# Rotary tables turned on chip from 40 short rows, and the product keys moved to SyncE's queue

## The chip, the cores and the metric

The kernel runs on 8 cores of one Trainium2 chip. Every core runs the same program on inputs that differ in two small tensors. The metric is device microseconds of the slowest core, as a median over runs. The cores exchange nothing: each computes 32 of the 256 tokens, and works out the keys and values of all 256 for itself.

## The reference

One decoder block in float32, batch 1, 256 tokens, width 1024:

```
mod = silu(c) @ w_ada + b_ada                      # six rows of 1024: shift, scale, gate, twice
h = rmsnorm(x, norm_mix_g) * (1 + sc_m) + sh_m
qa, ka, va, qi, ki, wi, qr, kr, vr, gr = split(h @ w_in)
qa, ka, qi, ki = rotate(..., inv_freq of 64)        # rotary positions, 32 frequencies
qr, kr = rotate(..., inv_freq of 128)               # 64 other frequencies
att = sparse_attention(qa, ka, va, index(qi, ki, wi))   # top 64 keys per query
ret = swish(gr) * groupnorm(retention(qr, kr, vr))
x = x + gt_m * (concat(att, ret) @ w_out)
h = rmsnorm(x, norm_ffn_g) * (1 + sc_f) + sh_f
q = h @ w_pq;  scores = q . sub_keys                # 8 heads, 2 x 128 keys, top 16 pairs
x = x + gt_f * sum_k gate_k * gelu(u_emb[e_k] . h) * v_emb[e_k]
out = rmsnorm(x, norm_final_g)
```

rotate takes position t and frequency f and turns each pair (x1, x2) by cos(t f) and sin(t f).

## The kernel before

There is no planner: each engine has its own hand-written stream of instructions, tied by semaphores, and the order is the order of the code.

**Weights.** All large weights come as 50 units of 1 MB (128 x 2048 float32) on SyncE's queue into a ring of 14 slots (ring0 to ring13). Unit n waits until unit n - 14 is used (counted by units_used when TensorE uses it, by mod_units_used when VectorE does). The order is in STREAM: modulation SC_M, SH_M (units 0 to 7), projections qi, ka (8 to 11), modulation GT_M, then qa, va, kr, modulation SC_F, qr, vr (28, 29), modulation SH_F (30 to 33), gr (34, 35), out (36 to 39), pq of quad 0 (40 to 43), pq of quad 1 (44 to 47), gate (48, 49). Behind unit 7 stands the load of tab, the rotary table in the core's own order of keys (128 partitions x 384: cos and sin of 32 and of 64 frequencies, two blocks of 128 keys). ScalarE issues xT at the start and, once gr is projected, the 1 MB of product keys (keys, which lie where h was). GpSimd loads rows (the bias and gain rows), the columns and kiwi, and later issues 32 gathers of 1 MB each, one expert per token and head slot, into the same ring, and at last the four pieces of gate_tail. Its first gather waits for eid, the numbers of the first 8 experts.

**Start.** VectorE makes index masks from iotas (ident, same_token, token_row), then multiplies the SC_M and SH_M units with c (L499), normalizes and modulates h (L521 and, on ScalarE, L378). TensorE meanwhile spreads the gain rows (L770) and picks each core's own rows out of tab with the 0/1 matrix token_row (L879, result own_tab).

**Middle.** TensorE projects ki (L885), wi (L889), transposes ki (L893), then qi, ka and so on (L830 for own tokens, L840 for all). VectorE rotates with tab or own_tab (L530 to L533). After out (L1006) and the second norm, each quad of heads is projected (L1039), transposed, scored against keys (L1052), and VectorE takes the top values and names the experts (L661 to L689).

**End.** VectorE dots each gathered row with h (L737), ScalarE takes gelu, TensorE adds the weighted v rows (L1077); the rest of the gate follows (L775, L778) and the final norm.

Of the kernel before, what the change touches and what calls it, by code (L numbers as in the profile page):

```python
# [62 lines left out]
for _part in STREAM:  # L63
    FIRST_UNIT[_part] = len(USER)
    for _ in range(UNITS_OF[_part[0]]):
# [15 lines left out]

FFN_GAIN_ROW = N_MOD * G
FIN_GAIN_ROW = FFN_GAIN_ROW + G
N_ROWS = FIN_GAIN_ROW + G


OWN = dict(c=(0, 8), half=(8, 10), quarter=(10, 14), row=(14, 15), token_of=(15, 16), token=(16, 17), decay=(17, 18),
           own_row=(18, 19), first=(19, 20), first_back=(20, 21))
OWN_W = 21
TAB = dict(att=(0, 128), ret=(128, 384))  # L90
TAB_W = 384
OWN_TAB = dict(att=(0, 64), ret=(64, 192))
KIWI = ATT_D + ATT_H


def build(nc, own_in, xT, stream, gate_tail, keys_in, rows_in, cols_in, kiwi_in, tables, experts, out):
    with ExitStack() as ctx:
# [11 lines left out]
        key_pos, key_later = sb("key_pos", T), sb("key_later", T)  # L109
        token_row = sb("token_row", P)  # L110
        causal, decay, distance = sb("causal", T), sb("decay", T), sb("distance", T)
        tab, own_tab = sb("tab", TAB_W), sb("own_tab", 192)
        rows = sb("rows", DQ)
# [29 lines left out]

        squares = part(KC, T)
        rot_key = part(TC, 512, again=True)
        rot_a, rot_b = part(512), part(512)
# [42 lines left out]

        def tb(name):  # L190
            return tab[:, TAB[name][0]:TAB[name][1]]

        def own_tb(name):
            return own_tab[:, OWN_TAB[name][0]:OWN_TAB[name][1]]

# [25 lines left out]

        MEAN, GAINS, C_ROW, X_OWN, OWN_ROWS = 7, 2, (0, 1), 3, 0
        MOD = {GT_M: 0, SC_F: 1, SH_F: 3}
# [15 lines left out]
        own_loaded, x_loaded = sem("own_loaded"), sem("x_loaded")  # L239
        counted, ident_ready, token_rows_ready = sem("counted"), sem("ident_ready"), sem("token_rows_ready")  # L240
        distance_ready, decay_exp = sem("distance_ready"), sem("decay_exp")
        x_own_ready, x_own_copied = sem("x_own_ready"), sem("x_own_copied")
        own_tab_ready, own_tab_copied = sem("own_tab_ready"), sem("own_tab_copied")
        rows_cleared, rows_loaded, cols_loaded = sem("rows_cleared"), sem("rows_loaded"), sem("cols_loaded")
        kiwi_loaded, tab_loaded = sem("kiwi_loaded"), sem("tab_loaded")
        keys_loaded = sem("keys_loaded")
# [56 lines left out]
        @block.sync  # L303
        def _(sp):
            sp.dma_start(own[:], own_in).then_inc(own_loaded, 16)
            for n in range(N_UNITS):
                if n >= RING:

                    sp.wait_ge(*used(n - RING))
                if n == FIRST_UNIT["in", "qi"]:  # L310
                    sp.dma_start(tab[:], tables).then_inc(tab_loaded, 16)
                sp.dma_start(unit(n)[:], stream[n, :, 0:UNIT]).then_inc(slot_loaded[n % RING], 16)
            sp.wait_ge(out_ready, 1)
            sp.dma_start(out[:, 0:P], result[:, 0:P]).then_inc(stored, 16)
            sp.wait_ge(stored, 32)
# [37 lines left out]
        def _(e):  # L353
# [105 lines left out]
        def _(e):  # L459
# [63 lines left out]

            def rotate(out, source, cos_sin, n, w, done, count=1):
# [3 lines left out]
                cos = cos_sin[:, None, None, 0:w].to_broadcast([P, n, 2, w])  # L528
                sin = cos_sin[:, None, None, w:2 * w].to_broadcast([P, n, 2, w])
# [13 lines left out]

            e.wait_ge(tab_loaded, 16)

            e.wait_ge(ki_ready, 1)
            for c in range(TC):
                rotate(pairs(ki2[:, c, :], 2, 32),
                       pairs(ps[:, KI, ATT_D * c:ATT_D * c + ATT_D], 1, 32).to_broadcast([P, 2, 2, 32]),
                       tb("att")[:, 64 * c:64 * c + 64], 2, 32, ki_rotated, c + 1)  # L550
            e.wait_ge(wi_ready, 1)
# [3 lines left out]
            def rotate_query(w):  # L555
                e.wait_ge(*made(("in", w)))
                n = P // RET_D if w == "qr" else P // ATT_D
                rotate(pairs(q_rot[w][:], n, 64 // n), pairs(ps[:, Q[w], 0:P], n, 64 // n),
                       own_tb("ret" if w == "qr" else "att"), n, 64 // n, q_rotated[w])

# [8 lines left out]
            def rotate_keys(w, n, width):  # L569
                e.wait_ge(*made(("in", w)))  # L570
                for c in range(TC):
                    table = tb("att" if w == "ka" else "ret")
                    rotate(pairs(rot_key[:, c, :], n, width), pairs(ps[:, KEYS[c], :], n, width),
                           table[:, 2 * width * c:2 * width * c + 2 * width], n, width, k_rotated[w], c + 1)

            e.wait_ge(own_tab_copied, 1)
            rotate_query("qi")
# [182 lines left out]
        def _(e):  # L760
# [19 lines left out]
            def open_gate():  # L780
# [11 lines left out]
                for dq in range(G):  # L792
                    bias = ident[:, G * GT_F + dq:G * GT_F + dq + 1]
                    gate_front(bias, dq, rows[:, 0:FRONT], start=False, stop=False)
# [87 lines left out]
            e.wait_ge(kiwi_loaded, 16)  # L882
            for k in range(KC):
# [209 lines left out]
def _tables():  # L1093
# [4 lines left out]

    def cos_sin(inv):
        ang = t[:, None] * inv[None, :]  # L1100
        return np.concatenate([np.cos(ang), np.sin(ang)], axis=1).astype(np.float32)

    def keys(cs):
        return cs.reshape(TC, P, -1).transpose(1, 0, 2).reshape(P, -1)

    def seen_from(core, cs):

        return keys(cs[_key_order(core)])

    cs_att, cs_ret = cos_sin(att), cos_sin(ret)  # L1110
    log_g = np.log(1.0 - 2.0 ** (-5.0 - np.arange(RET_H, dtype=np.float64)))
# [3 lines left out]
    for core in range(CORES):  # L1115
        first = TO * core
        out.append(np.concatenate([*same, first + p[:, None] % TO, -log_g[p // TO, None],
                                   p[:, None] + P * (TC - 1) - OTHERS, np.full((P, 1), first),
                                   np.full((P, 1), first - OTHERS)], axis=1).astype(np.float32))
    return out, [np.concatenate([seen_from(core, cs_att), seen_from(core, cs_ret)], axis=1) for core in range(CORES)]  # L1120

# [61 lines left out]
```

## Time and profile before

| | us |
|---|---|
| median of 3 runs | 282.73 (282.44 to 284.14) |
| profiled execution | 285.61 |
| slowest span in it (core 2) | 283.5 |
| other spans in it | 277.6 to 281.9 |
| TensorE busy, core 2 | 180.9 (64%) |
| VectorE busy, core 2 | 156.2 (55%) |
| moved by DMA, core 2 | 91.08 MB, mean 321 GB/s |

The time of an execution is that of the slowest core and has some microseconds around its span. The page of the profile is that of core 2. A share of busy time is a mean over stages with different limits, so the table only says that no compute engine is busy throughout.

### The profile page before, as it was taken

The numbers are of one execution on the slowest core, as the hardware profiler recorded it, in microseconds if no ns is written. First come the engines' busy times: TensorE is split into PE (matmuls) and PEld (weight loads), VectorE is DVE, ScalarE is ACT, GpSimd is POOL, SyncE is SP. The second block draws the span as 40 slices with busy tenths as digits, with TensorE's granted clock in tenths as the row PEclk, the third lists the DMA queues.
The fourth block names the chain that finished last, engine by engine and source line by source line (L and its number), as shares of the span: only waits on it lengthen the run. The fifth ranks groups of instructions, "written<-read, shape, count | busy, mean of one in ns | idle before, by whom it ended". The sixth has DMA issues, their size and how long they took to land.

```text
span 283.5 us, 3411 instructions; the slowest of 8 cores (277.6 to 283.5 us)
## 1 busy us (share of the span) xinstructions
PE 180.9 (64%) x1330; PEld 91.0 (32%) x1330; DVE 156.2 (55%) x393; ACT 37.6 (13%) x93; POOL 41.9 (15%) x47
## 2 busy tenths in 40 slices
PE   0770069999699999999966884346343333334954
PEld 0640036445344344645634451111000000000733
DVE  2469963059980294990332099496644544554444
ACT  2430030000100400101411230201000000000020
POOL 3000000000000000000000037537544332000120
PEclk9985557888668888888886888555555555555897
DMA  6999999999999999999999959999999999999990
GB/s 161 322 325 344 339 347 338 346 342 343 348 350 319 332 340 342 335 338 347 325 346 349 338 187 302 304 332 336 335 351 342 348 347 333 341 353 342 314 339 30
DMA packets 13295, 91.08 MB, mean 321 GB/s; under 512 B 1664, under 2 KB 2064, under 8 KB 2528
## 3 DMA queue, kind: packets, MB, share of 16 engines
q1 hardware_dynamic: 7632, 52.71, 54.4%
q0 software_dynamic: 5216, 36.01, 37.7%
q10 hardware_dynamic: 432, 2.16, 2.6%
q8 instruction: 10, 0.16, 0.2%
q14 instruction: 5, 0.04, 0.1%
HBM read 90.74 MB, written 0.13 MB: 321 GB/s over the span
## 4 chain that ended last, share of the span: by engine, by line
PE 40%; DMA 29%; DVE 23%; issue 3%; ACT 3%; another core or an unknown queue 1%; POOL 1%; DVEq 0%; POOLq 0%; ACTq 0%
DMA ring<-experts,eid 24%; PE ps L840 22%; DVE ring L499 8%; DMA ring<-gate_tail 4%; PE ps L830 2%; PE ps L885 2%; PE ps L848 2%; PE ps L1039 2%; DMA own<-own_in 2%; PE ps L867 2%; PE ps L1006 2%; PE ps L853 1%; PE ps L1026 1%; PE ps L1077 1%; PE ps L775 1%
## 5 line engine op out<-in xcount | busy, mean ns | idle before, releaser
L840 PE MATMUL ps<-ring,h 128*128 128x512 f32 x128 | 70.6, 719 | 0.0
L334 POOL DMA_INDIRECT ring<-experts,eid x32 | 36.4, 1137 | 196.7 <-DVE eid L689 163.3
L1077 PE MATMUL ps<-ring,lhs 128*32 128x256 f32 x256 | 32.8, 600 | 48.2 <-DVE lhs L728 48.2
L737 DVE CUSTOM_DVE_ANT_0 shared<-ring,shared 128x1024 f32<-128x1024 f32 x32 | 39.3, 1227 | 41.2 <-DMA ring<-experts,eid 41.0
L499 DVE CUSTOM_DVE_ANT_0 ring<-ring,c_row 128x1024 f32<-128x1024 f32 x40 | 46.4, 1220 | 4.6 <-DMA ring<-stream 4.4
L840 PEld LDWEIGHTS ps<-ring,h 128*128 128x128 f32 x128 | 28.7, 229 | 36.9 <-issue 36.9
L1077 PEld LDWEIGHTS ps<-ring,lhs 128*32 128x32 f32 x256 | 7.3, 137 | 71.4 <-issue 70.3
L449 ACT ACTIVATE gelus<-dots 128x1 f32<-128x1 f32 x32 | 6.5, 203 | 85.1 <-DVE dots L737 85.1
L355 ACT ACTIVATE shared<-ps 128x512 f32<-128x512 f32 (+1 forms) x16 | 7.9, 516 | 63.2 <-PE ps L848 27.2
L775 PE MATMUL ps<-ring,c_col 128*32 128x192 f32 x64 | 8.9, 435 | 8.1 <-issue 5.0
L879 PE MATMUL ps<-tab,token_row 128*128 128x64 f32 (+1 forms) x4 | 1.2, 462 | 16.5 <-DMA tab<-tables 16.5
L728 DVE TENSOR_SCALAR lhs<-same_token,gelus,pick_gate 128x32 f32<-128x32 f32 x32 | 9.5, 298 | 0.6 <-ACT gelus L449 0.5
L830 PE MATMUL ps<-ring,h 128*32 128x128 f32 x256 | 9.2, 306 | 0.0
L530 DVE TENSOR_TENSOR shared<-ps,tab 128x512 f32<-128x512 f32 (+1 forms) x6 | 3.3, 557 | 10.3 <-PE ps L893 6.2
L1039 PE MATMUL ps<-ring,hfT 128*32 128x256 f32 x128 | 9.0, 443 | 0.0
L853 PE MATMUL ps<-ident,c_col 128*128 128x128 f32 x16 | 3.8, 429 | 7.8 <-DVE c_col L481 7.8
L830 PEld LDWEIGHTS ps<-ring,h 128*32 128x32 f32 x256 | 8.1, 123 | 1.0 <-issue 0.7
L885 PE MATMUL ps<-h,kiwi 128*64 128x256 f32 x16 | 5.8, 541 | 2.4 <-ACT h L378 2.4
L661 DVE MAX8 val<-shared 128x8 f32<-128x128 f32 x4 | 1.1, 283 | 11.0 <-ACT shared L355 11.0
L778 PE MATMUL ps<-ring,c_col 128*32 128x64 f32 x64 | 4.6, 269 | 3.5 <-issue 3.5
L1062 PE MATMUL ps<-ident,same_token 128*128 128x128 f32 x40 | 6.6, 323 | 0.0
L1062 PEld LDWEIGHTS ps<-ident,same_token 128*128 128x128 f32 x40 | 5.8, 226 | 2.0 <-issue 2.0
(216 smaller groups left out, 179.3 us busy)
## 6 DMA issues: line engine op xcount, KB each, us to landing
ring<-stream SPq DMA_DIRECT2D x50, 1024.0 KB, 27.7
h<-xT ACTq DMA_DIRECT2D x1, 1024.0 KB, 8.0
h<-keys_in ACTq DMA_DIRECT2D x1, 1024.0 KB, 11.6
ring<-gate_tail POOLq DMA_DIRECT2D x1, 768.0 KB, 11.5
ring<-gate_tail POOLq DMA_DIRECT2D x2, 384.0 KB, 8.3
ring<-experts,eid POOLq DMA_INDIRECT x32, 32.6
ring<-gate_tail POOLq DMA_DIRECT2D x2, 256.0 KB, 4.4
kiwi<-kiwi_in POOLq DMA_DIRECT2D x1, 288.0 KB, 10.7
```

The lines of the kernel that those rows point to most:

```text
L334: pool.indirect_dma_start(out=unit(n)[:], out_offset=None, in_=experts, in_offset=bass.IndirectOffsetOnAxis(ap=eid[:, j:j + 1], axis=0)).t ...
L355: e.activation(to, source, ACT.Copy).then_inc(done, 1)
L499: last = e.tensor_tensor_reduce(w, w, c_row[:], 1.0, 0.0, ALU.mult, ALU.add, mod_col[:, at, k:k + 1])
L728: e.tensor_scalar(lhs[j % LHS_RING][:], same_token[:, 0:TO], gelus[:, j:j + 1], gates[:, j:j + 1], ALU.mult, ALU.mult).then_inc(lhs_ready, 1)
L737: e.tensor_tensor_reduce(u_prod, unit(n)[:, 0:D], h_spread, 1.0, 0.0, ALU.mult, ALU.add, dots[:, j:j + 1]).then_inc(dot_ready, 1)
L775: return e.matmul(ps[quarter(dq), GATE_FRONT, 0:FRONT], column.to_broadcast([P, TO]), w, **flags)
L830: last = e.matmul(ps[quarter(g), bank, 0:P], own(k), block_w[:, P * g:P * g + P], start=(k == 0), stop=(k == KC - 1))
L840: last = e.matmul(ps[:, banks[c], :], h[:, k, P * c:P * c + P], block_w, start=(k == 0), stop=(k == KC - 1))
L885: last = e.matmul(ps[0:ATT_D, KI_RAW, 0:T], kiwi[:, k, 0:ATT_D], h[:, k, 0:T], start=(k == 0), stop=(k == KC - 1))
L1039: last = e.matmul(ps[quarter(g), QRY[q], 0:2 * P], hfT[:, k % 2, TO * (k // 2):TO * (k // 2) + TO], unit(n)[:, first:first + 2 * P], start ...
L1062: e.matmul(ps[:, WARM, 0:P], same_token[:], ident[:], start=True, stop=True)
L1077: last = e.matmul(ps[quarter(dq), EXPERTS, 0:DQ], lhs[j % LHS_RING][:], unit(n)[:, first:first + DQ], start=(j == 0), stop=(j == N_GATHERS ...
```

## The change

The table tab, its load and the pick own_tab are gone. A position t is written as 32 a + b. The 32 rows of cos and sin for b = 0 to 31 and the 8 rows for a = 0 to 7 (times 32), each of 192 columns (96 cos, 96 sin), are appended to the rows tensor, whose unused bias rows are dropped (N_ROWS is 52, was 32). VectorE makes 0/1 matrices lo_pick, hi_pick and hi_own in its preamble; TensorE picks with them, in four matmuls of 192 columns, the row of a for both key blocks and for the own tokens, and the row of b (banks 4 and 5); ScalarE copies the row of b to SBUF; VectorE combines them by the sum formulas for cos and sin into angles, from which every rotation now reads. TensorE's transposes of ki, which overwrite bank 4, wait for that.

The keys are issued by SyncE in front of unit 44, after a wait for the gr projection.

```diff
@@ SyncE
-                if n == FIRST_UNIT["in", "qi"]:
-                    sp.dma_start(tab[:], tables).then_inc(tab_loaded, 16)
+                if n == FIRST_UNIT["pq", 1]:
+                    sp.wait_ge(*made(("in", "gr")))
+                    sp.dma_start(keys, keys_in).then_inc(keys_loaded, 16)
                 sp.dma_start(unit(n)[:], stream[n, :, 0:UNIT]).then_inc(slot_loaded[n % RING], 16)
@@ ScalarE
             copy(gains[:], ps[:, GAINS, :].rearrange("p (a n) -> p a n", a=2), gains_copied)
+            e.wait_ge(turns_ready, 1)
+            copy(lo_turn, turns(TC + 1, TC + 2).rearrange("p a z f -> p (a z) f"), lo_copied)
...
-            e.wait_ge(own_tab_ready, 1)
-            copy(own_tab[:], ps[:, OWN_ROWS, 0:192], own_tab_copied)
...
             e.wait_ge(*made(("in", "gr")))
-            e.dma_start(keys, keys_in).then_inc(keys_loaded, 16)
             e.activation(gate[:], ps[:, GR, 0:P], ACT.Exp, scale=-1.0).then_inc(gr_exp, 1)
@@ VectorE, preamble
-            e.tensor_scalar(token_row[:], token_at[:], owned("own_row"), None, ALU.is_equal).then_inc(token_rows_ready, 1)
+            e.tensor_scalar(lo_pick, token_at[:], owned("lo_at"), None, ALU.is_equal)
+            e.tensor_scalar(hi_own[:], owned("hi_at"), owned("first"), None, ALU.is_equal)
+            link(e.tensor_tensor(hi_pick, key_pos[:].rearrange("p (c t) -> p c t", c=TC),
+                                 token_at[:, None, :].to_broadcast([P, TC, P]), ALU.subtract))
+            e.tensor_scalar(hi_pick, hi_pick, owned("hi_at"), None, ALU.is_equal).then_inc(picks_ready, 1)
@@ VectorE, ahead of the rotation of ki
-            e.wait_ge(tab_loaded, 16)
+            e.wait_ge(lo_copied, 1)
+            for by, z in ((c_part, 0), (s_part, 1)):
+                last = e.tensor_tensor(by, turns(0, TC + 1), lo_turn[:, None, None, z, :].to_broadcast(shape), ALU.mult)
+            link(last)
+            e.tensor_tensor(angles[:, :, 0, :], c_part[:, :, 0, :], s_part[:, :, 1, :], ALU.subtract)
+            e.tensor_tensor(angles[:, :, 1, :], c_part[:, :, 1, :], s_part[:, :, 0, :], ALU.add).then_inc(angles_ready, 1)
+            e.wait_ge(angles_ready, 1)
@@ TensorE
-            e.wait_ge(tab_loaded, 16)
-            e.wait_ge(token_rows_ready, 1)
-            e.wait_ge(c_row_copied, 1)
-            for name, (first, end) in OWN_TAB.items():
-                at = (end - first) * (TC - 1)
-                last = e.matmul(ps[:, OWN_ROWS, first:end], token_row[:], tb(name)[:, at:at + end - first],
-                                start=True, stop=True)
-            last.then_inc(own_tab_ready, 1)
+            e.wait_ge(picks_ready, 1)
+            for at, pick in enumerate((*(hi_pick[:, c, :] for c in range(TC)), hi_own[:].to_broadcast([P, P]), lo_pick)):
+                last = e.matmul(ps[:, TURNS + at // 2, DQ * (at % 2):DQ * (at % 2) + 2 * N_FREQ], pick, rows[:, 0:2 * N_FREQ],
+                                start=True, stop=True)
+            last.then_inc(turns_ready, 1)
...
             e.wait_ge(ki_raw_copied, 1)
+            e.wait_ge(angles_ready, 1)
             for c in range(TC):
                 last = e.transpose(ps[:, KI, ATT_D * c:ATT_D * c + ATT_D], ki_raw[0:ATT_D, P * c:P * c + P],
@@ host
-        "rows_in": np.concatenate([b_ada[0], norm_ffn_g[0], norm_final_g]).reshape(N_ROWS, DQ),
+        "rows_in": np.concatenate([np.concatenate([b_ada[0][GT_F * D:], norm_ffn_g[0], norm_final_g]).reshape(-1, DQ),
+                                   turn_rows]),
```

SyncE's stream before:

```order
L305 DMA own<-own_in 128x21
L312 DMA ring<-stream 128x2048 x8
L311 DMA tab<-tables 128x384
L312 DMA ring<-stream 128x2048 x42
L314 DMA out<-result 128x128
```

And in the changed kernel, where L323 is the issue of the keys (they lie in h's place), waiting for units_used:

```order
L316 DMA own<-own_in 128x22
L324 DMA ring<-stream 128x2048 x44
L323 DMA h<-keys_in 128x2048
L324 DMA ring<-stream 128x2048 x6
L326 DMA out<-result 128x128
```

One load fell out behind unit 7, and one came in between units 43 and 44.

TensorE between the gain rows and the first projection of queries, before:

```order
L770 MATMUL ps<-rows,ident 32x256 [waits rows_loaded]
L770 MATMUL ps<-rows,ident 32x256 x7
L879 MATMUL ps<-tab,token_row 128x64 [waits c_row_copied,token_rows_ready,tab_loaded]
L879 MATMUL ps<-tab,token_row 128x128
L885 MATMUL ps<-h,kiwi 64x256 [waits h_even,kiwi_loaded]
```

The same place in the changed kernel (shared is the tile that holds hi_pick and lo_pick):

```order
L790 MATMUL ps<-rows,ident 32x256 [waits rows_loaded]
L790 MATMUL ps<-rows,ident 32x256 x7
L896 MATMUL ps<-rows,shared 128x192 [waits picks_ready]
L896 MATMUL ps<-rows,shared 128x192
L896 MATMUL ps<-rows,hi_own 128x192
L896 MATMUL ps<-rows,shared 128x192
L903 MATMUL ps<-h,kiwi 64x256 [waits h_even,c_row_copied,kiwi_loaded]
```

The two picks that waited for tab became four that wait for VectorE's masks only; L903 is L885 of before, L912 is L893.

VectorE between its blocks of h and the rotation of ki, before:

```order
L521 TENSOR_SCALAR h<-h,mix_scale,mix_shift 128x256 [waits affine_ready]
L521 TENSOR_SCALAR h<-h,mix_scale,mix_shift 128x256 x3
L530 TENSOR_TENSOR shared<-ps,tab 128x128 [waits ki_ready,tab_loaded]
L531 TENSOR_TENSOR shared<-ps,tab 128x128
L532 TENSOR_TENSOR ki<-shared 128x2x32 [waits v_chain]
```

And now:

```order
L536 TENSOR_SCALAR h<-h,mix_scale,mix_shift 128x256 [waits affine_ready]
L536 TENSOR_SCALAR h<-h,mix_scale,mix_shift 128x256 x3
L562 TENSOR_TENSOR shared<-ps,shared 128x576 [waits lo_copied]
L562 TENSOR_TENSOR shared<-ps,shared 128x576
L564 TENSOR_TENSOR angles<-shared 128x3x96 [waits v_chain]
L565 TENSOR_TENSOR angles<-shared 128x3x96
L544 TENSOR_TENSOR shared<-ps,angles 128x128 [waits ki_ready,angles_ready]
```

Four operations stand in front of the first rotation, which reads angles instead of tab.

## Rows read from the trace of the kernel before

**Rows 1.** Spans of the cores and their mean granted TensorE clock: cores 2, 3, 4.
```profile
core 2: 283.5 us, clock 0.696
core 3: 278.6 us, clock 0.693
core 4: 281.9 us, clock 0.742
```

**Rows 2.** Chain of waits of core 2: start us, us, what.
```profile
155.25 4.56 PE ps L1039 x64
...
161.32 0.77 PE ps L1052 x16
```

**Rows 3.** Windows, core 2: us, busy per engine, PEclk, DMA share, GB/s.
```profile
39.00:43.50 4.50, 4.09 (x11) 2.33 (x12) 1.05 (x4) 1.95 (x5) 0.00 (x0) 0.53 0.96 326
43.50:48.00 4.50, 4.50 (x85) 3.47 (x87) 1.69 (x8) 0.56 (x2) 0.00 (x0) 0.81 1.01 351
150.00:165.00 15.00, 12.39 (x142) 7.48 (x145) 3.33 (x16) 2.88 (x7) 0.00 (x0) 0.74 1.00 344
165.00:170.00 5.00, 3.94 (x74) 2.76 (x67) 4.55 (x22) 2.02 (x4) 2.70 (x3) 0.81 0.40 131
170.00:175.00 5.00, 2.67 (x16) 0.99 (x13) 4.66 (x21) 0.81 (x3) 3.78 (x5) 0.96 0.90 301
175.00:263.00 88.00, 33.96 (x248) 9.01 (x249) 47.87 (x113) 7.35 (x31) 29.91 (x26) 0.51 1.00 337
```

**Rows 4.** The same windows of core 3 (first row) and core 4 (second row).
```profile
165.00:167.50 2.50, 2.11 (x48) 1.80 (x48) 2.29 (x9) 0.58 (x2) 1.96 (x3) 0.81 0.72 200
...
165.00:170.00 5.00, 3.38 (x50) 2.12 (x48) 3.70 (x17) 2.45 (x5) 3.78 (x5) 0.50 0.99 329
```

**Rows 5.** Timeline of POOL on cores 2, 3, 4 in turn: first gather.
```profile
166.69 1.02 POOL L334 DMA_INDIRECT ring<-experts,eid  x1 [163.33 <-DVE eid L689]
...
164.27 1.02 POOL L334 DMA_INDIRECT ring<-experts,eid  x1 [160.91 <-DVE eid L689]
...
159.57 1.02 POOL L334 DMA_INDIRECT ring<-experts,eid  x1 [156.21 <-DVE eid L689]
```

**Rows 6.** DMA issues, core 2: KB each, median us to landing.
```profile
h<-keys_in ACTq DMA_DIRECT2D x1, 1024.0 KB, 11.6
...
tab<-tables SPq DMA_DIRECT2D x1, 192.0 KB, 27.1
...
rows<-rows_in POOLq DMA_DIRECT2D x1, 32.0 KB, 9.1
```

**Rows 7.** Timeline of core 2, 35 to 46 us.
```profile
35.81 1.22 PE L879 MATMUL ps<-tab,token_row 128*128 128x64 f32 x4 [16.50 <-DMA tab<-tables]
...
38.66 1.38 DVE L521 TENSOR_SCALAR h<-h,mix_scale,mix_shift 128x256 f32<-128x256 f32 x4
...
39.41 5.79 PE L885 MATMUL ps<-h,kiwi 128*64 128x256 f32 x16 [2.38 <-ACT h L378]
...
45.74 0.36 PE L893 MATMUL ps<-ident,ki_raw 64*128 64x64 f32 x2
```

**Rows 8.** Groups by line and shape, core 2: a product read from PSUM.
```profile
L530 DVE TENSOR_TENSOR shared<-ps,tab 128x512 f32<-128x512 f32 x4 | 2.8, 689 | 4.1 <-PE ps L840 4.0
```

**Rows 9.** Timeline of core 2: the first modulation block.
```profile
13.07 1.22 DVE L499 CUSTOM_DVE_ANT_0 ring<-ring,c_row 128x1024 f32<-128x1024 f32 x1 [3.88 <-DMA ring<-stream]
```

**Rows 10.** Timeline of core 2 around the issue of the keys.
```profile
135.61 4.20 SPq L312 DMA_DIRECT2D ring<-stream  x7
...
136.05 2.30 PE L830 MATMUL ps<-ring,h 128*32 128x128 f32 x64
...
138.81 0.33 ACTq L417 DMA_DIRECT2D h<-keys_in  x1
```

**Rows 11.** Timeline of core 6: last out blocks, scoring.
```profile
137.95 1.93 PE L1006 MATMUL ps<-ring,mixT 128*32 128x256 f32 x16 [1.09 <-DMA ring<-stream]
...
153.29 0.65 PE L1052 MATMUL ps<-h,shared 128*32 128x128 f32 x16 [0.56 <-ACT shared L355]
```

More of the change, by code:

```diff
@@ L79, with build @@
 EIDS_AT = (0, PTOP // 2, PTOP)
-FFN_GAIN_ROW = N_MOD * G
+GT_F_ROW = 0
+FFN_GAIN_ROW = GT_F_ROW + G
 FIN_GAIN_ROW = FFN_GAIN_ROW + G
-N_ROWS = FIN_GAIN_ROW + G
+LO_ROW = FIN_GAIN_ROW + G
+HI_ROW = LO_ROW + TO
+N_ROWS = HI_ROW + T // TO
 OWN = dict(c=(0, 8), half=(8, 10), quarter=(10, 14), row=(14, 15), token_of=(15, 16), token=(16, 17), decay=(17, 18),
[L88 to L92, printed above, removed]
+           first=(18, 19), first_back=(19, 20), lo_at=(20, 21), hi_at=(21, 22))
+OWN_W = 22
+FREQ = {32: 0, 64: 32}
+N_FREQ = 96
+OWN_ANGLES = TC
 KIWI = ATT_D + ATT_H
-def build(nc, own_in, xT, stream, gate_tail, keys_in, rows_in, cols_in, kiwi_in, tables, experts, out):
+def build(nc, own_in, xT, stream, gate_tail, keys_in, rows_in, cols_in, kiwi_in, experts, out):
     with ExitStack() as ctx:
@@ L109, in build @@
         key_pos, key_later = sb("key_pos", T), sb("key_later", T)
-        token_row = sb("token_row", P)
+        hi_own = sb("hi_own", 1)
         causal, decay, distance = sb("causal", T), sb("decay", T), sb("distance", T)
-        tab, own_tab = sb("tab", TAB_W), sb("own_tab", 192)
+        angles = sb("angles", TC + 1, 2, N_FREQ)
         rows = sb("rows", DQ)
@@ L144, in build @@
         squares = part(KC, T)
+        lo_pick, hi_pick = part(P), part(TC, P)
+        lo_turn = part(2, N_FREQ)
+        by_cos, by_sin = part((TC + 1) * 2 * N_FREQ), part((TC + 1) * 2 * N_FREQ)
         rot_key = part(TC, 512, again=True)
@@ L188, in owned, with cos_sin @@
             return own[:, OWN[name][0]:OWN[name][1]]
[L190 to L194, printed above, removed]
+        def cos_sin(c, width):
+            return [angles[:, c, z, FREQ[width]:FREQ[width] + width] for z in range(2)]
         iota = key_at[:, 0:PTOP]
@@ L219, in used @@
             return units_used if pe else mod_units_used, count
-        MEAN, GAINS, C_ROW, X_OWN, OWN_ROWS = 7, 2, (0, 1), 3, 0
+        MEAN, GAINS, C_ROW, X_OWN, TURNS = 7, 2, (0, 1), 3, 4
         MOD = {GT_M: 0, SC_F: 1, SH_F: 3}
@@ L296, in build, with turns @@
         rs_ready, out_ready, back_ready, stored = sem("rs_ready"), sem("out_ready"), sem("back_ready"), sem("stored")
+        def turns(c0, c1):
+            at = ps[:, TURNS:TURNS + 2, :].rearrange("p b (a n) -> p (b a) n", a=2)[:, c0:c1, 0:2 * N_FREQ]
+            return at.rearrange("p a (z f) -> p a z f", z=2)
         def gather_landed(e, j):
@@ L522, in _, with rotate @@
                                 ALU.add).then_inc(h_odd, 1)
-            def rotate(out, source, cos_sin, n, w, done, count=1):
+            def rotate(out, source, c, n, w, done, count=1):
                 a = rot_a[:, 0:2 * n * w].rearrange("p (n z w) -> p n z w", n=n, z=2)
                 b = rot_b[:, 0:2 * n * w].rearrange("p (n z w) -> p n z w", n=n, z=2)
-                cos = cos_sin[:, None, None, 0:w].to_broadcast([P, n, 2, w])
-                sin = cos_sin[:, None, None, w:2 * w].to_broadcast([P, n, 2, w])
+                cos, sin = (v[:, None, None, :].to_broadcast([P, n, 2, w]) for v in cos_sin(c, w))
                 e.tensor_tensor(a, source, cos, ALU.mult)
@@ L542, in row_modulation @@
                 e.tensor_tensor(mod_col[:, i, :], mod_col[:, i, :], in_cols[:, 1 + i, :], ALU.add).then_inc(mod_col_ready, 1)
-            e.wait_ge(tab_loaded, 16)
+            shape = [P, TC + 1, 2, N_FREQ]
+            c_part, s_part = (v.rearrange("p (c z f) -> p c z f", c=TC + 1, z=2) for v in (by_cos, by_sin))
+            e.wait_ge(lo_copied, 1)
[5 more added lines that the diff above has]
+            e.wait_ge(angles_ready, 1)
             e.wait_ge(ki_ready, 1)
@@ L549, in _ @@
                        pairs(ps[:, KI, ATT_D * c:ATT_D * c + ATT_D], 1, 32).to_broadcast([P, 2, 2, 32]),
-                       tb("att")[:, 64 * c:64 * c + 64], 2, 32, ki_rotated, c + 1)
+                       c, 2, 32, ki_rotated, c + 1)
             e.wait_ge(wi_ready, 1)
@@ L792, in open_gate @@
                 for dq in range(G):
-                    bias = ident[:, G * GT_F + dq:G * GT_F + dq + 1]
+                    bias = ident[:, GT_F_ROW + dq:GT_F_ROW + dq + 1]
                     gate_front(bias, dq, rows[:, 0:FRONT], start=False, stop=False)
@@ L1097, in _tables, with cos_sin @@
     ret = (1.0 / (np.float32(10000.0) ** np.linspace(0.0, 1.0, RET_D // 2, dtype=np.float32))).astype(np.float32)
-    def cos_sin(inv):
-        ang = t[:, None] * inv[None, :]
+    def cos_sin(inv, at):
+        ang = at.astype(np.float64)[:, None] * inv[None, :]
         return np.concatenate([np.cos(ang), np.sin(ang)], axis=1).astype(np.float32)
[L1103 to L1110, printed above, removed]
+    lo, hi = t[:TO], t[::TO]
+    turn_rows = np.zeros((TO + T // TO, DQ), np.float32)
+    turn_rows[:, 0:2 * N_FREQ] = cos_sin(np.concatenate([att, ret]), np.concatenate([lo, hi]))
     log_g = np.log(1.0 - 2.0 ** (-5.0 - np.arange(RET_H, dtype=np.float64)))
@@ L1117, in _tables @@
         out.append(np.concatenate([*same, first + p[:, None] % TO, -log_g[p // TO, None],
-                                   p[:, None] + P * (TC - 1) - OTHERS, np.full((P, 1), first),
-                                   np.full((P, 1), first - OTHERS)], axis=1).astype(np.float32))
-    return out, [np.concatenate([seen_from(core, cs_att), seen_from(core, cs_ret)], axis=1) for core in range(CORES)]
+                                   np.full((P, 1), first), np.full((P, 1), first - OTHERS), p[:, None] - LO_ROW,
+                                   TO * (p[:, None] - HI_ROW)], axis=1).astype(np.float32))
+    return out, turn_rows
 def kernel(x, c, w_ada, b_ada, norm_mix_g, w_in, w_out, norm_ffn_g, w_pq, sub_keys, u_emb, v_emb, norm_final_g):
@@ L1153 @@
     xT = x[0].reshape(T, KC, P).transpose(2, 1, 0)
-    own_columns, tables = _tables()
+    own_columns, turn_rows = _tables()
     common = {
@@ L1170 @@
             **common,
-            "tables": np.ascontiguousarray(tables[core]),
             "xT": np.pad(xT[:, :, _key_order(core)].reshape(P, KC * T), [(0, 0), (0, X_PITCH - KC * T)]),
@@ L1175 @@
     nc = bacc.Bacc("TRN2", target_bir_lowering=False, num_devices=1)
-    names = ("own_in", "xT", "stream", "gate_tail", "keys_in", "rows_in", "cols_in", "kiwi_in", "tables", "experts")
+    names = ("own_in", "xT", "stream", "gate_tail", "keys_in", "rows_in", "cols_in", "kiwi_in", "experts")
     args = [nc.dram_tensor(n, maps[0][n].shape, F32, kind="ExternalInput").ap() for n in names]
```

14 lines of the change are left out of this document (6 added, 8 removed).

## The prediction

> **What bounds the kernel now.** I read the spans of the cores first, since the time is that of the slowest. Core 2 ends at 283.5 us and its two neighbours in the list at 278.6 and 281.9 [rows 1]; the profiled execution took 285.61 us, so 2.1 us lie around the span. Next, the chain of waits of core 2: in its middle it is a chain of TensorE work, not of transfers. The first quad's query projection starts at 155.25, the scoring at 161.32 [rows 2], and the first gather is issued at 166.69 [rows 5]. Third, the windows of core 2 beside that chain: the DMA engines are busy all the time (share 1.00 at 344 GB/s in 150 to 165, 1.00 at 337 in 175 to 263), except in 165 to 175, where the shares 0.40 and 0.90 leave 5 x 0.60 + 5 x 0.10 = 3.5 us idle [rows 3]. So a core is bound by bytes at about 340 GB/s, plus, on a core whose first expert numbers come late, a hole between the end of the stream and the first gathered rows. Fourth, the same windows on other cores: core 3, first gather at 164.27 [rows 5], has 2.5 x 0.28 = 0.7 us of hole; core 4, at 159.57, has none (share 0.99) [rows 4]. Core 4 has the latest first gather of the six cores beside 2 and 3. The hole begins, by either core, with a first gather later than 163.2 (166.69 - 3.5) to 163.6 (164.27 - 0.7).
>
> The slow start of cores 2 and 3 is a matter of TensorE's clock: granted 0.81, between its two levels, where it was held at 0.50 (1.2 GHz) until about 43.5 [rows 3]. Which core is granted what is nothing that the change touches.
>
> **The tables.** The load of tab goes: 192 KB [rows 6]. In its place come 20 more rows of 1 KB (52 instead of 32, the 32 KB of rows 6) and one more column of own (0.5 KB). Net 171.5 KB = 175,616 bytes less, at 340 GB/s 0.52 us of DMA time. It stands behind unit 7 on SyncE's queue, so units 8 to 49 come 0.5 us earlier. Bounds: 0.51 us at 344 GB/s, 0.52 at 337, and nothing at all on a core with a hole, where the stream merely ends 0.5 us earlier and the hole grows to 4.0 us, since the numbers of the experts come from TensorE's chain.
>
> TensorE loses L879, 1.22 us for 2 matmuls of 64 + 128 = 192 columns at the low clock [rows 7], and gets 4 of 192 columns (768): by that row at most 4 x 1.22 = 4.9 us, right behind the gain rows. It waited 16.50 us for tab there [rows 7], so from 19.3 on it is free until 35.8: hidden by more than 11 us. Without that cover (a rows or pick operand that is late) it would delay L885 only from 39.4 on. At 39.41 L885 waits for h, not for tab [rows 7], so that the lost wait buys nothing: VectorE's modulation columns and h are what is late, before and after.
>
> VectorE gets three operations more in its preamble. 128x512 from PSUM takes 689 ns [rows 8], so these of up to 256 columns take together under 1.1 us; VectorE idled 3.88 us for the first unit at 13.07 [rows 9]. Hidden. It gets four operations before the first rotation: two of 576 columns from PSUM, by rows 8 at 689 x 576/512 = 775 ns each, and two of 288, at half of that, 388 each: 2.33 us, with two semaphore hand-overs some 2.7. It is done with its h blocks at 38.66 + 1.38 = 40.0, so the angles are ready at 42.7. The new wait on TensorE stands in front of L893, which ran at 45.74 [rows 7]: 3.0 us in hand. Queued behind that wait are the transposes of ki, then all the projections. The cost is 0; from 2.3 us (no hand-over) to 4.7 (every operation at twice its row) it stays inside 5.7, the distance from 40.0 to 45.74. ScalarE copies 192 columns early instead of the same 192 later: 0.
>
> **The keys.** The issue leaves ScalarE's stream, where it stood at 138.81 [rows 10] beside the copy of innerT: 0 to 0.05 us of the chain. On SyncE it now stands ahead of unit 44 with a wait for the gr projection. Before, units 43 to 49 went out in one row from 135.61; gr's projection runs from 136.05 for 2.30, to 138.35 [rows 10]. So units 44 to 49, the second quad's weights and the gate's, and the keys all leave 2.7 us later than unit 44 could. What covers this is what is already queued: unit 43 itself, issued at 135.61, is 1.05 MB / 340 = 3.1 us, and units 40 to 42, the rest of the first quad's, stand ahead of it. With only the 3.1 us of unit 43 there would be nothing to pay. Cost 0; if the whole cover were gone, 2.7 us.
>
> The order of bytes also changes: 1 MB of keys used to take part in the traffic from 138.81 on, landing 11.6 us later [rows 6], at 150.4, for a use at 161.32 [rows 2]. Now the six units and the keys leave in that order, and all must be in when the DMA engines run dry, at about 166.5 (the hole of 3.5 us ends by about 170): the last six units are 6 x 3.1 = 18.5 us, so the keys land at about 148, 13 us before their use. On core 6, where TensorE waits for the out weights (last wait, 1.09 us, ends at 137.95) and scores at 153.29 [rows 11], the keys left at the end of gr as well, ahead of that wait. There the out weights now come 3.1 us earlier and so may everything up to the scoring, to about 150, still behind the keys at 148; but core 6 has no hole, so its first gathers only join the same DMA engines earlier. Worth 0 at the end.
>
> The DMA engines as the Trainium skill has them ("DMA: Bandwidth & Descriptors", section on queues, rings and completion order): every DMA engine takes turns between the queue rows that have work, and the SyncE and ScalarE rows run on the same 16 engines. By this rule the keys lose their turns and must wait behind all of SyncE's queue; this speaks against the change. The trace agrees with its first half: the keys took 11.6 us on their own row where tab, a fifth of their bytes, took 27.1 on SyncE's [rows 6].
>
> **Sum.** Against the profiled execution: core 2 itself 0, so 285.6; a core bound by bytes alone -0.5. The median run of before, 282.73, is 2.9 us under the profiled one. With the same 2.1 us around it its slowest span is 280.6, inside the spans of cores 3 and 4, and 2.9 is nearly the 3.5 us of core 2's hole. So I take the median run to be one whose slowest core has little or no hole, and forecast 282.7 - 0.5 = **282.2 us**. The three runs lie 1.7 us apart, so this cannot be told from no change: only about 1% (2.8 us) can be told from it by a measurement of this kernel.
>
> **Rivals.**
> - *The hole decides in most runs.* For it: the core with the hole was the slowest. Against it: the median lies 2.9 under. It gives 282.7, or up to 283.2 if the odd run counts. 25%.
> - *The keys were in the way.* Where a core both waits for the out weights and has a hole, the first gather comes up to 3.1 us earlier and the hole shrinks by as much: 282.7 - 0.5 - 3.1 = 279.1 at most, with a partial effect 281. Against it: core 2 waited for no out weights in its chain, and core 6 has no hole. 8%.
> - *TensorE wakes later (slower).* L879 was a short burst 3.6 us ahead of L885; without it the engine idles unbroken from about 21 to 39.4. The clock rose about 4.1 us after L885 began (0.53 as the mean of 39 to 43.5, then 0.81) [rows 3]. If it rises 4.1 us later still, work of 4.1 us runs at 0.50 instead of 0.81 and loses 4.1 x (1 - 0.50/0.81) = 1.6 us. It decides on a core whose first gather is at 163.2 or later, or within 1.6 of it: 282.7 + 1.6 = 284.3. Against it: the burst was only 1.22 us long and did not raise the clock. 7%.
> - The Trainium skill ("TensorE: Matmul & The Clock Gate", Part 1) says that the point at which the clock rises varies from run to run of one kernel. By this the burst would hardly matter, and the case above is scatter, not an effect.
> - *Slow angles or a starved queue (slower).* Either the angles need more than 5.7 us, so that ki's transposes wait, or SyncE's wait outlasts the queued units: 1 to 2.7 us on a core with a hole, 285. 5%.
> - *The bytes are not given back.* The stream goes at the pace of freed slots, not of bandwidth: then 282.7. Against it: share 1.00. 5%.
>
> My forecast has the remaining 50%. The range takes it with the rival of the hole, the scatter of the three runs (-0.3 to +1.4) and the later clock: 281.2 to 284.2. Faster by over 1% needs the second rival nearly in full, 5%; slower by over 1% needs 2.8 us, a starved queue with a late clock, or a median that falls on the slower of the runs with either, 7%; within 1% 88%.
>
> **What would show it.** In the changed trace: q1 moves one load of 192 KB less and 1 MB more, q10 1 MB less; the stream's idle stretch before the gathers starts 0.5 us earlier; L896 (the turns) runs at about 19 to 23; the angles end by 43 and L912 starts within 0.3 us of the copy of ki_raw; cores like 6 issue their first gather about 3 us earlier, cores like 2 at the same time; the DMA share in 130 to 160 stays at 0.99 or more. The forecast is wrong if that share drops behind the new wait, if first gathers of cores granted 0.81 move, or if the slowest core of most runs turns out to be one with a hole that shrank.

## The result, and the profile after

| | before | changed |
|---|---|---|
| first comparison, 12 runs each, median | 282.94 us (282.21 to 284.14) | 282.08 us (281.55 to 282.95) |
| ratio, 95% interval | | 0.9965 (0.995 to 0.998) |
| second comparison (e10), 29 and 12 runs, median | 283.00 us | 282.71 us |
| ratio, 95% interval | | 0.9996 (0.9978 to 1.0013) |
| slowest span of the profiled execution | 283.5 us | 280.9 us |

A small gain: 0.9 us in one comparison, 0.3 us and inside its error in the other. The forecast, 0.5 us or 0.998, lies at the edge of the first interval and just inside the second.

A steadier figure than the slowest core is the mean span of all 8 cores, averaged over the runs. Where it is used below it is given against before on the same chip, with two standard errors; in the second comparison it fell by 0.44 +- 0.20 us.

The profiled execution took 282.95 us, with these spans of the cores and mean granted clocks (before: [rows 1]):

```profile
core 0: 278.5 us, clock 0.738
core 1: 280.6 us, clock 0.741
core 2: 278.5 us, clock 0.745
core 3: 278.5 us, clock 0.740
core 4: 280.9 us, clock 0.740
core 5: 278.3 us, clock 0.739
core 6: 279.4 us, clock 0.709
core 7: 280.1 us, clock 0.721
```

No core stands out as core 2 did, which ended 1.6 us behind the next core and 3.4 us or more behind the other six. The windows of core 4, now the slowest (us, busy time per engine, PEclk, DMA share, GB/s), answer to [rows 3, 4]:

```profile
150.00:165.00 15.00, 8.43 (x80) 2.98 (x80) 10.10 (x46) 0.38 (x1) 7.19 (x8) 0.50 1.00 342
165.00:175.00 10.00, 4.10 (x54) 2.42 (x50) 5.87 (x27) 2.83 (x6) 5.15 (x6) 0.50 1.01 333
175.00:263.00 88.00, 35.45 (x292) 11.65 (x292) 45.43 (x98) 7.57 (x32) 24.00 (x21) 0.53 1.00 338
```

The share never falls: core 4 has no hole. It still ends 2.6 us behind core 5, which has no hole either; neither bytes nor holes say why, and this spread between cores stays open. Core 7, the one with the latest first gather (162.94, clock at 0.81 in 160 to 165), has no hole in 165 to 175 either:

```profile
165.00:175.00 10.00, 5.11 (x98) 3.94 (x98) 9.24 (x41) 2.82 (x6) 7.74 (x9) 0.71 0.99 332
```

The DMA issues on core 4 (KB, us to landing), for [rows 6]:

```profile
h<-keys_in SPq DMA_DIRECT2D x1, 1024.0 KB, 26.5
...
rows<-rows_in POOLq DMA_DIRECT2D x1, 52.0 KB, 9.0
...
own<-own_in SPq DMA_DIRECT2D x1, 11.0 KB, 2.9
```

The keys take 26.5 us to land by SyncE's queue instead of 11.6 by ScalarE's. The timeline of core 4 at the start, for [rows 7]: the turns, h, the angles, the transposes of ki.

```profile
18.43 0.92 PE L896 MATMUL ps<-rows,shared 128*128 128x192 f32 x4
...
19.51 0.49 PE L896 MATMUL ps<-rows,shared 128*128 128x192 f32 x2
...
38.04 1.38 DVE L536 TENSOR_SCALAR h<-h,mix_scale,mix_shift 128x256 f32<-128x256 f32 x4
...
38.79 5.68 PE L903 MATMUL ps<-h,kiwi 128*64 128x256 f32 x16 [18.78 <-ACT h L392]
39.34 1.41 DVE L562 TENSOR_TENSOR shared<-ps,shared 128x576 f32<-128x576 f32 x2
40.79 0.46 DVE L564 TENSOR_TENSOR angles<-shared 128x288 f32<-128x288 f32 x1
41.17 0.45 DVE L565 TENSOR_TENSOR angles<-shared 128x288 f32<-128x288 f32 x1
...
44.96 0.33 PE L912 MATMUL ps<-ident,ki_raw 64*128 64x64 f32 x2
```

The angles are done at 41.62, 3.3 us ahead of the transposes. The keys, the last unit of out, the scoring and the first gather, for [rows 5, 10, 11], on the same core:

```profile
123.10 0.33 SPq L323 DMA_DIRECT2D h<-keys_in  x1
123.47 14.70 SPq L324 DMA_DIRECT2D ring<-stream  x6
...
134.29 1.07 PE L1025 MATMUL ps<-ring,mixT 128*32 128x256 f32 x16 [1.75 <-DMA ring<-stream]
...
149.98 1.08 PE L1071 MATMUL ps<-h,shared 128*32 128x128 f32 x16 [0.56 <-ACT shared L367]
...
155.68 1.02 POOL L346 DMA_INDIRECT ring<-experts,eid  x1 [152.29 <-DVE eid L709]
```

Core 4 waits 1.75 us for the last unit of out. Core 7, which was granted a clock of 0.81 from 100 to 130, comes to out so late that all four units are there:

```profile
137.62 5.72 PE L1025 MATMUL ps<-ring,mixT 128*32 128x256 f32 x64
```

On core 4 the keys land at 123.10 + 26.5 = 149.6; who waited for them, by the keys' own view:

```profile
  PEld ps L1071: 0.9, 1
```

This 0.9 us is the whole idle time of TensorE's weight loads, most of which was there before too: its matmuls idle 0.56 us ahead of L1071, no more than ahead of L1052 in [rows 11]. So on core 4 the keys come just in time. On cores 0, 1, 2, 3 and 5 the idle time ahead of L1071 is 0.94 to 1.90 us and ends when the keys land, so there they cost 0.4 to 1.3 us. The first gather leaves at 155.68 on core 4 (159.57 on this core before [rows 5]).

### The profile page after: what moved, and what is told of

It is laid out like the page before. It is cut to its first block, busy times and chain, and to the rows that moved or that the text cites. A ratio compares the mean times of both kernels' runs of the same rounds, so it can differ in the third digit from the quotient of the medians.

```text
span 280.9 us, 3425 instructions; the slowest of 8 cores (278.3 to 280.9 us)
## 1 busy us (share of the span) xinstructions
PE 166.2 (59%) x1334; PEld 83.5 (30%) x1334; DVE 159.5 (57%) x400; ACT 37.6 (13%) x93; POOL 41.0 (15%) x47
## 4 chain that ended last, share of the span: by engine, by line
DMA 52%; PE 24%; DVE 18%; issue 2%; ACT 2%; SPq 1%; DVEq 0%; POOLq 0%; ACTq 0%
DMA ring<-experts,eid 26%; DMA ring<-stream 21%; PE ps L860 13%; DVE ring L514 8%; DMA ring<-gate_tail 4%; PE ps L903 2%; PE ps L887 2%; PE ps L873 1%; DVE shared L757 1%; PE ps L850 1%; DMA own<-own_in 1%; PE ps L1096 1%; PE ps L795 1%; DVE h L524 1%; PE ps L1058 1%
## 5 line engine op out<-in xcount | busy, mean ns | idle before, releaser
L860 PE MATMUL ps<-ring,h 128*128 128x512 f32 x128 | 56.2, 595 | 0.0
L860 PEld LDWEIGHTS ps<-ring,h 128*128 128x128 f32 x128 | 23.9, 190 | 28.2 <-issue 28.1
L367 ACT ACTIVATE shared<-ps 128x512 f32<-128x512 f32 (+2 forms) x17 | 8.2, 505 | 66.6 <-PE ps L868 25.1
L903 PE MATMUL ps<-h,kiwi 128*64 128x256 f32 x16 | 5.7, 533 | 18.8 <-ACT h L392 18.8
L1058 PE MATMUL ps<-ring,hfT 128*32 128x256 f32 x128 | 11.6, 508 | 8.5 <-DMA ring<-stream 8.5
L795 PE MATMUL ps<-ring,c_col 128*32 128x192 f32 x64 | 6.3, 509 | 9.7 <-DMA ring<-stream 5.9
L903 PEld LDWEIGHTS ps<-h,kiwi 128*64 128x64 f32 x16 | 3.0, 198 | 21.3 <-issue 20.6
L1058 PEld LDWEIGHTS ps<-ring,hfT 128*32 128x32 f32 x128 | 4.3, 134 | 15.3 <-DMA ring<-stream 12.1
L850 PEld LDWEIGHTS ps<-ring,h 128*32 128x32 f32 x256 | 6.7, 110 | 3.4 <-DMA ring<-stream 2.6
L544 DVE TENSOR_TENSOR shared<-ps,angles 128x128 f32<-128x128 f32 (+1 forms) x9 | 4.2, 467 | 4.9 <-PE ps L912 3.8
L1025 PE MATMUL ps<-ring,mixT 128*32 128x256 f32 x64 | 5.6, 509 | 1.8 <-DMA ring<-stream 1.8
## 6 DMA issues: line engine op xcount, KB each, us to landing
h<-keys_in SPq DMA_DIRECT2D x1, 1024.0 KB, 26.5
```

What stands on the lines that cost most here:

```text
L367: e.activation(to, source, ACT.Copy).then_inc(done, 1)
L795: return e.matmul(ps[quarter(dq), GATE_FRONT, 0:FRONT], column.to_broadcast([P, TO]), w, **flags)
L850: last = e.matmul(ps[quarter(g), bank, 0:P], own(k), block_w[:, P * g:P * g + P], start=(k == 0), stop=(k == KC - 1))
L860: last = e.matmul(ps[:, banks[c], :], h[:, k, P * c:P * c + P], block_w, start=(k == 0), stop=(k == KC - 1))
L903: last = e.matmul(ps[0:ATT_D, KI_RAW, 0:T], kiwi[:, k, 0:ATT_D], h[:, k, 0:T], start=(k == 0), stop=(k == KC - 1))
L1058: last = e.matmul(ps[quarter(g), QRY[q], 0:2 * P], hfT[:, k % 2, TO * (k // 2):TO * (k // 2) + TO], unit(n)[:, first:first + 2 * P], start ...
```

## The experiments

Two theories at the start. **Bytes:** the traffic is saturated, 172 KB less is the whole gain. **Keys in the way:** 1 MB less ahead of the out weights brings the experts' numbers forward and closes holes, and that is part of the gain. Three groups of four kernels, those of a group on one chip. The kernels that were to differ by less than 1 us have 12 runs each, the others 4 to 6, before has 23, 11 and 29.

### Each part alone

Tables only (the changed kernel with the keys back on ScalarE):

```diff
-                if n == FIRST_UNIT["pq", 1]:
-                    sp.wait_ge(*made(("in", "gr")))
-                    sp.dma_start(keys, keys_in).then_inc(keys_loaded, 16)
...
             e.wait_ge(*made(("in", "gr")))
+            e.dma_start(keys, keys_in).then_inc(keys_loaded, 16)
```

> The tables part alone: turned on chip as in the changed kernel, the keys issued by ScalarE as before. If the bytes are all of the gain (172 KB less), this is 0.5 us under before (ratio 0.998) and the profile has a hole in the DMA traffic ahead of the gathers on cores with a low clock as before. If the keys are what matters, this is within 0.2 us of before (ratio 0.999 to 1.001). If both count, it has about half of the 0.9 us.

Measured: 282.07 us against 282.67, ratio 0.9989 (0.9973 to 1.0006); mean span -0.44 +- 0.22 us. The hole that was expected on cores with a low clock is not in this profile: core 4, with the latest first gather (163.09), has a share of 0.99 in 160 to 175. So it is not the move of the keys that keeps the changed profile free of holes.

Keys only (before, with the three lines above added to SyncE and ScalarE's issue removed):

> The keys part alone: issued by SyncE ahead of unit 44, tables loaded as before. Theory of the bytes: no change (ratio 0.999 to 1.001), though first gathers come 2 to 3 us earlier on cores that wait for the out weights. Rival, the keys were in the way: the out weights 3 us earlier take the hole away on cores with a low clock, and the time falls by 0.4 to 0.8 us (ratio 0.997 to 0.9985).

Measured: 282.16 us, ratio 0.9985 (0.9973 to 0.9997); mean span -0.11 +- 0.16 us. First gathers did come earlier. Timeline of POOL, core 4, first with the tables alone:

```profile
163.09 1.03 POOL L343 DMA_INDIRECT ring<-experts,eid  x1 [159.69 <-DVE eid L707]
```

and with the keys alone:

```profile
157.10 1.02 POOL L337 DMA_INDIRECT ring<-experts,eid  x1 [153.73 <-DVE eid L691]
```

These two cores are not alike, though: the first was granted 0.81 and did not wait for the out weights, the second waited for them. The mean over the cores that wait for the out weights compares like with like: the first gather leaves at 158.6 before (6 cores), 158.4 with the tables alone (4), 156.2 with the keys alone (8) and 156.1 in the changed kernel (6). The move of the keys brings it forward by 2.3 us, the tables by 0.1 or 0.2. On cores granted 0.81 in 100 to 130, which do not wait for the out weights, it does not clearly move: 160.24 to 163.09 on four cores with the tables alone, 160.21 and 162.94 on two of the changed kernel.

The mean span says that the bytes are the gain of a typical core. The median of the slowest core says that the keys may have a share as well: their interval excludes 1, if only just, and the ratio of 0.9985 is the edge of what was expected of the rival.

### The price of a byte

Before, with six more loads of the table (1.18 MB in rows of 1536 bytes), and before with one more unit (1.05 MB in rows of 8192 bytes), both at the place of the table's load, into a part of shared that is free there:

```diff
                     sp.dma_start(tab[:], tables).then_inc(tab_loaded, 16)
+                    for i in range(6):
+                        at = 2048 + 384 * i
+                        sp.dma_start(shared[:, at:at + 384], tables).then_inc(more_loaded, 16)
```

> Before with six more loads of the 192 KB table behind the first (1.18 MB, 1536-byte rows), nobody waits for them but a late copy. By bytes at 340 GB/s: 3.5 us slower (ratio 1.012). If short rows cost more DMA time than their bytes (the rival for a gain of 0.9 instead of 0.5), 5 us or more (ratio 1.018). If holes on the slowest core swallow it, under 3 us.

Measured: 286.89 us, ratio 1.0149 (1.0126 to 1.0171); mean span +4.25 +- 0.20 us, which is 3.6 us per MB, between what was expected by bytes and by dear rows.

> Before with one more 1 MB unit (8192-byte rows) at the place of the table load. By bytes: 3.1 us slower (ratio 1.011). Per MB the same as the six short-row loads if only bytes count; cheaper per MB than those if short rows are dearer.

Measured: 286.38 us, ratio 1.0135 (1.0114 to 1.0157); mean span +3.21 +- 0.33 us, 3.1 us per MB. The long rows cost what 340 GB/s says (1.0486 MB / 340 = 3.1), the short ones a sixth more. With the slowest core alone the two cost the same (4.2 and 3.7 us for 1.18 and 1.05 MB), so that short rows are dearer is likely, not settled. The two kernels also differ in the number of loads, six against one, which no run separates from the length of the rows. The DMA records point the same way: the packets of SyncE's queue took 158.8 us (mean of the cores) with the six loads and 157.5 us with the one, at nearly the same 53.89 and 53.75 MB.

### A late first gather

The first gather waits for all 16 experts of quad 0, in four kernels:

```diff
-                    pool.wait_ge(eid_ready, EIDS_AT.index(j) + 1)
+                    pool.wait_ge(eid_ready, max(2, EIDS_AT.index(j) + 1))
```

> Before, with the first gather waiting for all 16 experts of quad 0 instead of the first 8, which makes it some 7 us later (173.4 instead of 166.2 on core 2 of the profile). If a first gather later than 163.4 leaves a hole that is paid in full, first gathers at about 165 on fast cores and up to 172 on slow ones give holes of 2 to 9 us and a time 3 to 7 us over before (ratio 1.01 to 1.025). If the hole is made good later, 1.00.

Measured: 287.84 us against 283.47, ratio 1.0163 (1.0134 to 1.0192). Core 6 of the profile, span 287.6, its first gather and its windows:

```profile
170.62 1.02 POOL L334 DMA_INDIRECT ring<-experts,eid  x1 [167.26 <-PE ps L778]
```

```profile
165.00:175.00 10.00, 5.70 (x106) 3.87 (x98) 9.25 (x40) 2.83 (x6) 3.47 (x4) 0.71 0.34 122
175.00:263.00 88.00, 28.11 (x208) 6.00 (x208) 43.45 (x96) 7.16 (x30) 31.34 (x29) 0.51 0.99 336
```

Its DMA engines idle 10 x 0.66 = 6.6 us and run at the usual 336 GB/s afterwards: the hole is not made good.

> The same late first gather with the tables part alone. Theory (bytes only count where there is no hole): the experts' numbers come no earlier by it except by the 0.6 us that the out weights come earlier, so within 0.6 us of the late version of before.

Measured: 288.74 us, ratio to before 1.0176 (1.0150 to 1.0201). That is 0.9 us over the late version of before by the median, more than the 0.6 expected, and 0.58 +- 0.47 us under it by the mean span.

> The same late first gather with the keys part alone. Theory (the keys were in the way of the out weights): first gathers some 3 us earlier than in the late version of before on cores that wait for the out weights, the hole smaller by up to 3 us, and the time 1.5 to 3 us under it. Bytes only: no difference from the late version of before.

Measured: 288.34 us, ratio to before 1.0155 (1.0125 to 1.0184). The time of the slowest core did not fall by the 1.5 to 3 us expected. The mean span did: 1.54 +- 0.91 us under the late version of before. Core 4 gathered at 161.98 and had no hole, but core 7 gathered at 169.50 and ended at 286.4. Its window:

```profile
165.00:175.00 10.00, 6.93 (x110) 4.57 (x102) 8.99 (x39) 2.83 (x6) 4.42 (x5) 0.59 0.52 176
```

> The same late first gather in the changed kernel. Keys in the way: 2 to 3.5 us under the late version of before. Bytes only: 0 to 0.6 us under it.

Measured: 288.10 us, ratio to before 1.0168 (1.0135 to 1.0201); mean span 1.38 +- 0.69 us under the late version of before. The 2 to 3.5 us expected did not come here either. The mean of the slowest spans is 286.3, 286.8, 285.9 and 286.1 us in the four kernels: no difference within errors of 1.2 to 1.4 us. What a hole costs can be read from the 32 cores of these four profiles: the span grows by 1.1 +- 0.2 us for every us that the DMA engines idle between 155 and 180, so a hole is paid in full.

Whom the keys help can be read from the late version with the keys moved. Its cores 0 to 5 wait for the out weights (core 4 for 1.96 us, until 134.29) and have holes of 1.3 us or less. Its cores 6 and 7 were granted 0.81 in 100 to 130, come to out after its weights (138.24 and 137.29, without a wait), and have holes of 3.6 and 4.9 us. So moving the keys helps the cores that wait for the out weights; a core whose TensorE was granted less clock gets nothing from it, and sets the time when holes decide.

### One part put back, and the place of the keys

The changed kernel with 192 KB loaded behind unit 7 that nobody reads:

```diff
+                if n == FIRST_UNIT["in", "qi"]:
+                    sp.dma_start(more[:], tables).then_inc(more_loaded, 16)
```

> The changed kernel with a load of 192 KB in 1536-byte rows put back behind unit 7, into a tile that nobody reads. If bytes count at 3.4 to 3.6 us per MB (as the larger extra loads gave), its cores' mean span is 0.6 to 0.7 us over that of the changed kernel and near that with the keys alone moved. If the tables' gain came from elsewhere (the wait for tab, the pick), it equals the changed kernel.

Measured: 283.10 us against 283.00, ratio 1.0021 (1.0000 to 1.0042); mean span 0.76 +- 0.24 us over that of the changed kernel.

> The changed kernel itself, on the same chip as the other three, for their comparison: 0.7 to 1.1 us under before (ratio 0.996 to 0.9975); the cores' mean span 0.5 to 0.7 us under that of before.

Measured: 282.71 us, ratio 0.9996 (0.9978 to 1.0013); mean span -0.44 +- 0.20. The median moved less than expected, the mean span nearly as much. The load put back undoes all of the gain and somewhat more: with it the mean span is 0.32 +- 0.22 us over before, where that of the keys alone (-0.11) had been expected. It moves 20.5 KB more than before, which is under 0.1 us; whether the rest is scatter or a small cost of the work put in the load's place stays open.

The keys ahead of the gate units instead of ahead of quad 1's:

```diff
-                if n == FIRST_UNIT["pq", 1]:
+                if n == FIRST_UNIT["gate", GT_F]:
```

> The changed kernel with the keys one step later on SyncE: ahead of the gate units instead of ahead of quad 1's. They then land at about 160 instead of 148; the scoring of quad 0, at 150 to 153 otherwise, waits for them, first gathers come at 165 to 167 on every core, a hole of 2 to 3 us and 282.1 + 1.5 to 3 us (ratio to before 1.003 to 1.008). If the place in the queue does not matter, as the changed kernel.

Measured: 288.87 us, ratio 1.0206 (1.0187 to 1.0226), 6.2 us over the changed kernel where 1.5 to 3 had been expected. The scoring of core 0, and its windows:

```profile
162.75 1.08 PE L1071 MATMUL ps<-h,shared 128*32 128x128 f32 x16 [12.58 <-DMA h<-keys_in]
```

```profile
165.00:175.00 10.00, 7.21 (x154) 4.64 (x146) 9.14 (x43) 2.83 (x6) 5.01 (x6) 0.90 0.51 168
```

TensorE waits 12.58 us for the keys, the first gather leaves at 168.47. I had let it leave some 5 us after 160 to 162 at most and put the keys' landing at 160; they landed later, and from the scoring to the gather it takes 5.7. The holes are 4.0 to 7.3 us long instead of 2 to 3.

The keys on ScalarE's own queue row, but issued when the last out unit has landed:

```diff
+            n = FIRST_UNIT["out", 0] + UNITS_OF["out"] - 1
+            e.wait_ge(slot_loaded[n % RING], 16 * (n // RING + 1))
+            e.dma_start(keys, keys_in).then_inc(keys_loaded, 16)
             e.wait_ge(x1_sums, 1)
```

> The changed tables, keys still issued by ScalarE on its own queue row, but only when the last out unit has landed (about 134). If what matters is that the keys' bytes pass behind the out weights, this equals the changed kernel (first gathers at 155 to 158 on cores that wait for out). If it is SyncE's queue itself, or the freed issue on ScalarE, that matters, this equals the tables alone (first gathers 157 to 163). The keys take half the traffic from there and must land by 150, or the scoring waits for them.

Measured: 282.61 us, ratio 0.9987 (0.9973 to 1.0000); mean span -0.24 +- 0.17, that is 0.21 +- 0.20 over the changed kernel. Core 4:

```profile
135.16 0.34 ACTq L437 DMA_DIRECT2D h<-keys_in  x1
...
148.09 1.07 PE L1058 MATMUL ps<-ring,hfT 128*32 128x256 f32 x16 [2.19 <-DMA ring<-stream]
...
150.83 1.93 PE L1058 MATMUL ps<-ring,hfT 128*32 128x256 f32 x16 [1.68 <-DMA ring<-stream]
...
154.53 1.08 PE L1071 MATMUL ps<-h,shared 128*32 128x128 f32 x16 [0.57 <-ACT shared L364]
...
160.22 1.02 POOL L343 DMA_INDIRECT ring<-experts,eid  x1 [156.83 <-DVE eid L709]
```

The first gather did not come earlier than with the tables alone (158.52 to 161.84 over the cores): there the keys share the traffic with quad 0's weights instead of the out weights, and TensorE waits 2.19 and 1.68 us for the last two of them. The order on the way to the first gather matters for when it leaves: out, then quad 0, then keys. In time it shows little as long as it leaves by 163: 0.21 us here, at the edge of its error.

## Why the prediction was right, point by point

**The number.** The forecast of -0.5 us lies between the two measured medians, -0.9 and -0.3. The range of 3 us would have held no change at all as well, so that it held says little. The prediction took only 1% as measurable; the intervals came out at 0.15 to 0.2% to each side.

**Bound.** By bytes plus a hole: shown, up to the spread of 2.6 us between the cores of the changed profile, none of which has a hole. Added bytes cost 3.1 to 3.6 us per MB, and the late kernels pay their holes in full.

**Tables, -0.52 us.** Right in kind and within the error in size: -0.44 +- 0.22 alone, 0.76 +- 0.24 when put back. The 340 GB/s may price this load a little low; by the 3.6 us per MB of the same short rows the 192 KB cost 0.71 us, and the 171.5 KB net are worth 0.63. The rival that bytes are not given back fell with this.

**A core with a hole gains nothing.** The runs do not contradict it for a core that TensorE's clock holds back: the slowest spans of the late kernels lie within 0.9 us of each other, with errors of 1.2 to 1.4. For the late tables alone the mean span still fell by 0.58 +- 0.47 us. A likely reason, not shown by itself, is one that I had overlooked: on cores that wait for the out weights the experts' numbers themselves come earlier when fewer bytes stand ahead.

**TensorE's, VectorE's and ScalarE's operations, 0.** Right: L896 took 1.6 us on core 4, from 18.4 to 20.0 (at most 4.9 said, priced at the low clock; the granted clock there was 1.00). The four operations took 2.28 us, with no gap for hand-overs (2.33 said, 2.7 with them), and were done 3.3 us ahead of L912 (3.0 said).

**SyncE's wait, 0.** Right: the share is 1.00 in 150 to 165 on core 4, and 0.99 or 1.00 in 130 to 160 on every core, as the prediction had named for a sign.

**The keys, 0.** Nearly right for a typical core (-0.11 +- 0.16), with two sizes off. They landed at 149.6 on core 4, not at about 148, and on five of the six cores that wait for the out weights they became the last thing that the scoring waits for, at 0.4 to 1.3 us. So the first gather of these cores came forward by 2.3 us and not by 3.1. The rival that the keys were in the way is true as a mechanism and small as a sum, since few cores of before have a hole (two of eight in its profile). Its share of the slowest core's time is what stays open: ratio 0.9985 with an interval that ends at 0.9997, and a whole change that gave 0.9965 in one comparison and 0.9996 in the other.

**The keys' turns.** On SyncE's queue the keys took 26.5 us to land instead of 11.6, and e11 shows what that costs one step later, 12.58 us of wait. By the Trainium skill ("DMA: Bandwidth & Descriptors", section on queues, rings and completion order) each DMA engine takes turns between the queue rows that have work. The trace agrees: behind SyncE's other loads the keys have no turns of their own.

**TensorE wakes later.** Not seen: by windows of 1 us the granted clock rose 4.3 us after L903 began and 3.7 us after L885 did, in the mean of the eight cores of each profile. That is 0.6 us later, within the scatter from core to core (0.9 and 0.6), and not 4.1. It was not tested by itself. The 4.1 us from L885 to the rise was a misreading too: 0.53 as the mean of 39 to 43.5 puts the rise at 43.1, 3.7 us after L885 began.

**The median run of before has little hole.** It fits, and is not shown, as only one execution of before was profiled: its 285.61 us lies above all twelve timed runs (up to 284.14), and over 23 runs of before on one chip the slowest core averaged 280.6 us and all cores 279.3; a hole of 3.5 us in most runs would stand out further. That the profiled execution was such a rare one was a guess from three runs, and a lucky one.

## What to carry to other kernels

When the transfer engines are busy from start to end, a removed load is worth its bytes, and instructions in its place cost next to nothing as long as other waits cover them; look first for the place where they fall idle, which is paid in full, and for what orders the work up to it. Move a large load behind what the next stage needs first, and check that it does not become the last thing the stage waits for: one step further back cost 6 us here. When the slowest of several cores sets the time, judge a change of half a microsecond by the mean of all cores too.

## What the hardware showed

On top of a saturated queue, six loads with rows of 1536 bytes cost 3.6 us per MB and one load with rows of 8192 bytes 3.1, by mean spans with errors of 0.2 and 0.3 us per MB. The cores of one program were granted different clocks in the same stretch of the same execution: in 46 to 48 of the profile of before TensorE was busy throughout on all eight cores, at 0.81 on cores 2 and 3 and at 1.00 on the other six. In 160 to 165 of the changed profile it was 0.81 on core 7 and 0.50 on core 4; in the ten microseconds before, TensorE had been busy for 8.92 us on core 7 and for 5.72 us on core 4.
